# Level 16 of a chunked linear recurrence written in place, and the bare key as operand of level 1

### What does this kernel compute?

```python
b = jnp.cumsum(gi, axis=-2)
diff = b[:, :, :, None, :] - b[:, :, None, :, :]
decay = jnp.exp(jnp.where(causal, diff, -jnp.inf))
scores = jnp.einsum('bhtd,bhtsd,bhsd->bhts', qi, decay, ki)
o = jnp.einsum('bhts,bhse->bhte', scores, vi) + \
    jnp.einsum('bhtd,bhde->bhte', qi * jnp.exp(b), state)
```

### Which lines change?

MERGED loses level 16, so that level joins 64 and 32: four products of 16x16 for each head, written in place, instead of one 128x64 product and one predicated copy for each unit. At level 1, where the left run is the key's own token, the key itself is the stationary operand; the subtraction covers only the right tokens, and one exponential and one multiplication are left out.

```diff
-MERGED = LEVELS[1][2:]
+MERGED = LEVELS[1][3:]
...
-            parts[0][0:64, 64:128] = 1.0
-            parts[0][0:32, 32:64] = 1.0
-            parts[0][64:96, 96:128] = 1.0
+            for r in [r for r in LEVELS[1] if r not in MERGED]:
+                for s in range(0, P, 2 * r):
+                    parts[0][s:s + r, s + r:s + 2 * r] = 1.0
...
-                        eng.activation(ev[:, :, 0, :], xv[:, :, 0, :], ACT.Exp, scale=-1.0)
+                        if r > 1:
+                            eng.activation(ev[:, :, 0, :], xv[:, :, 0, :], ACT.Exp, scale=-1.0)
...
+                    if r == 1:
+                        eng.tensor_tensor(x[:, :, 1], bv[:, :, 1], bv[:, :, 0], ALU.subtract).then_inc(decay_ready.sem, 1)
+                        return
...
                     for half, src in enumerate((kk, q)):
+                        if r == 1 and half == 0:
+                            continue
...
-                            mm = eng.matmul(bank[:, col:col + w // 2], m,
+                            mm = eng.matmul(bank[:, col:col + w // 2],
+                                            m if r > 1 else kk[:, i * T1 + tk:i * T1 + tk + w],
                                             m.rearrange("p (g two r) -> p g two r", two=2, r=r)[:, :, 1, :],
                                             start=True, stop=True)
```

### Where does the old version spend its time?

How to read it: one execution, slowest core, us unless ns; L and a number is a source line. 1 busy time by engine, 2 the same in 40 slices (tenths; PEclk the granted TensorE clock), 3 DMA queues, 4 the chain that set the end, 5 groups by cost and what they waited for, 6 DMA issues and landing times.

```text
span 3581.9 us, 55266 instructions
## 1 busy us (share of the span) xinstructions
PE 3458.1 (97%) x20526; PEld 3022.5 (84%) x20526; DVE 1705.4 (48%) x2666; ACT 1178.9 (33%) x1908; POOL 1340.0 (37%) x530
## 2 busy tenths in 40 slices
PE   7998999989989999999999989999999989999999
PEld 6988999989989999888877768887888867788887
DVE  5475534544755345532546654245424545634241
ACT  2464323224643233222235432122222223432122
POOL 3212443423124444344432224444444434244443
PEclk9999999999999999999999989999999999999999
DMA  3212233322122323232322113333333323133333
GB/s 106 72 43 59 82 94 88 94 65 68 40 59 88 94 83 99 76 101 86 100 77 59 54 56 95 96 94 94 88 99 93 95 82 94 48 94 94 94 94 94
DMA packets 570035, 294.79 MB, mean 82 GB/s; under 512 B 10663, under 2 KB 568358, under 8 KB 569782
## 3 DMA queue, kind: packets, MB, share of 16 engines
q1 hardware_dynamic: 568724, 291.36, 27.9%
q0 software_dynamic: 768, 1.11, 0.1%
q10 hardware_dynamic: 418, 0.62, 0.0%
HBM read 290.96 MB, written 2.10 MB: 82 GB/s over the span
## 4 chain that ended last, share of the span: by engine, by line
PE 55%; issue 32%; POOL 8%; DVE 3%; ACT 1%; POOLq 0%; DMA 0%; SPq 0%; ACTq 0%; DVEq 0%
PE big L2029 46%; POOL wlow L712 8%; PE big L2433 3%; PE big L2070 2%; PE misc L2083 1%; DVE mix_lev L1565 0%; PE misc L2482 0%; PE misc L2094 0%; PE misc L2120 0%; PE misc L2201 0%; DVE fresh L1541 0%; PE big L2516 0%; ACT whigh L726 0%; DMA load_xin<-in_x 0%; PE misc L2134 0%
## 5 line engine op out<-in xcount | busy, mean ns | idle before, releaser
L712 POOL TENSOR_TENSOR wlow<-raw,whigh 128x1024 fp32r<-128x1024 f32 (+1 forms) x508 | 1329.8, 2618 | 2210.1 <-ACT whigh L726 2210.1
L726 ACT CAST whigh<-raw 128x1024 fp32r<-128x1024 f32 (+1 forms) x508 | 563.7, 1110 | 2021.3 <-PE big L2029 1905.7
L2029 PE MATMUL big<-xhigh,whigh 128*128 128x512 f32 (+1 forms) x1744 | 550.5, 352 | 0.0
L2029 PE MATMUL big<-xlow,whigh 128*128 128x512 f32 (+1 forms) x1744 | 545.3, 349 | 0.0
L2029 PE MATMUL big<-xhigh,wlow 128*128 128x512 f32 (+1 forms) x1744 | 542.7, 347 | 0.0
L2029 PE MATMUL big<-ffn_x2l,whigh 128*128 128x264 f32 (+1 forms) x2016 | 539.7, 322 | 0.0
L2029 PE MATMUL big<-ffn_x2h,whigh 128*128 128x264 f32 (+1 forms) x2016 | 537.0, 320 | 2.1 <-DVE ffn_zg L1477 2.1
L2029 PE MATMUL big<-ffn_x2h,wlow 128*128 128x264 f32 (+1 forms) x2016 | 538.4, 321 | 0.0
L2029 PE MATMUL big<-ffn_hidl,whigh 128*128 128x264 f32 (+1 forms) x1408 | 421.4, 340 | 0.0
L2029 PE MATMUL big<-ffn_hidh,wlow 128*128 128x264 f32 (+1 forms) x1408 | 420.9, 339 | 0.0
L2029 PE MATMUL big<-ffn_hidh,whigh 128*128 128x264 f32 (+1 forms) x1408 | 419.1, 338 | 0.0
(11 more groups left out here) (402 smaller groups left out, 4026.4 us busy)
## 6 DMA issues: line engine op xcount, KB each, us to landing
raw<-in_ffn_w_gate_up SPq DMA_DIRECT2D x176, 512.0 KB, 3.7
raw<-in_ffn_w_down SPq DMA_DIRECT2D x96, 704.0 KB, 4.5
raw<-in_ffn_w_up SPq DMA_DIRECT2D x88, 512.0 KB, 3.7
raw<-in_w_in SPq DMA_DIRECT2D x52, 512.0 KB, 3.7
raw<-in_gmlp_w_in SPq DMA_DIRECT2D x32, 512.0 KB, 3.9
raw<-in_attn_w_in SPq DMA_DIRECT2D x24, 512.0 KB, 3.6
raw<-in_w_out SPq DMA_DIRECT2D x16, 512.0 KB, 3.6
raw<-in_gmlp_w_out SPq DMA_DIRECT2D x16, 512.0 KB, 3.6
```

Source lines behind the costliest of these rows:

```text
L712: eng.tensor_tensor(wlow[:, at0:at0 + n], raw[:, at0:at0 + n], whigh[:, at0:at0 + n].bitcast(F32), ALU.subtract).then_inc(slab_split, 1)
L726: eng.copy(whigh[:, at0:at0 + w], raw[:, at0:at0 + w]).then_inc(high_rounded, 1)
L2029: mm = eng.matmul(wide(big, slot, T)[:, c:c + n], w[:, (s * KC + k) * P:(s * KC + k + 1) * P], x[:, (x0 + k) * width + c:(x0 + k) * width ...
```

### How fast was the old version?

| | before |
|---|---|
| median of 3 runs (range) | 3581.43 us (3579.23 to 3594.86) |
| the profiled execution's own time | 3583.7 us |
| its span in the trace | 3581.9 us |
| TensorE matmul busy, share of the span | 3458.1 us, 97% |
| VectorE / ScalarE / GpSimd busy | 48% / 33% / 37% |
| TensorE busy, unit loop, 930 to 955 us | 24.42 of 25.00 us |
| VectorE busy, same stretch | 21.25 of 25.00 us |
| TensorE busy, end of the loop, 980 to 1003 us | 19.25 of 23.00 us |

### What did the forecast say?

The prediction took TensorE to bound the kernel in the unit loop. Added TensorE instructions, about +10 us, minus 2.5 us of shortened waits gave +7 us, or 3588 us, with a range of 3578 to 3597 us.

### Faster or slower?

The edit hardly moved the run time (-0.32%).

| | before | after |
|---|---|---|
| median of 18 runs each (range) | 3584.99 us (3579.23 to 3595.49) | 3572.65 us (3570.27 to 3578.06) |
| ratio after / before, 95% interval | | 0.9968 (0.9961 to 0.9975) |
| the profiled execution's own time | 3583.7 us | 3575.74 us |
| its span in the trace | 3581.9 us | 3573.9 us |
| TensorE matmul busy, whole span | 3458.1 us | 3457.2 us |

By the medians the change made the kernel 12.3 us faster; by the ratio it is 0.32%, and its interval leaves out 1. The forecast was +7 us.

A forecast was written before the change was run, and what follows sets the result against it.

The forecast's parts named there:

- The price of a 16x16 product: TensorE, in-place levels: eight added small products for each head at 60 to 75 ns each; 8 to 12 us net over 32 heads.
- The removed 128x64 product: TensorE, merged levels: two instructions fewer for each head at 116 ns each, saving 0.23 us.
- TensorE bounds, VectorE nearly keeps up: Unit loop: TensorE busy 24.42 of 25 us, VectorE 21.25; VectorE and ScalarE savings count only where TensorE waits for them.
- What the waits give back: TensorE's waits for selected scores (5.5 us in one layer) and last levels (0.6) shrink, returning 2 to 3 us over both layers.
- What level 1 takes off VectorE's round: Each unit: VectorE loses one product of 0.28 us and half a subtraction; ScalarE loses one exponential, given no time.
- The way to a faster kernel that the prediction named: Small products cost 30 ns or less each, and shorter VectorE work starts TensorE's units earlier; ending near 3576 us.

### Why was the prediction wrong?

The kernel became 12.3 us faster; the forecast was 7 us slower, with a range that began 5 us above the measured time. That the change stayed within 0.5% of the kernel before, which had been given 0.89, came of terms that were wrong in sign and size, so it is luck.

**The main cause of the outcome.** It lies in the loops over the units of the two mixer layers, which shrank by 12.7 us in the traces. VectorE, with its waits for ScalarE, set the pace there from the middle of a layer's loop on, and the change gave these two less to do for each unit, while the small products that were to cost TensorE 8 to 12 us cost it nothing on balance. Counted on TensorE, about 6 us are its own instructions (one head's scores take 0.19 us less, with 32 heads in all) and 6.8 us are its waits. This count is not what each would bring alone. Over four units of layer 1, all at full clock, the change gave 2.74 us (from 49.66 to 46.92 us, and the same within 0.04 us in layer 0). VectorE's and ScalarE's shorter work with TensorE's old instructions gave 1.84 us of it, and TensorE's shorter instructions with VectorE's and ScalarE's old work gave 0.07 us. Over both whole loops in single traces the two gave 9.2 and 3.8 us, in part by the clock.

**Which part of the change brings it.** The level-1 part (the key as operand) gives most of the fall in waits: added to level 16 in place, it cut TensorE's idle time over six units from 6.51 to 3.42 us; alone on the kernel before it cut it from 5.65 to 2.47 us. Level 16 in place, alone, cut none of it: idle time rose from 5.65 to 6.51 us while busy time fell by 2.25 us. Over the four units at full clock the key alone gave 1.75 us and level 16 alone 0.70.

**The price of a 16x16 product: this term failed, and it turned the sign.** The prediction divided the 0.45 us that six in-place instructions of levels 64 and 32 took and priced each small one at 60 to 75 ns, which made 8 to 12 us net over 32 heads. Measured, eight cost 0.04 us, some 5 ns each: fourteen in-place instructions take 0.49 us. A kernel with every 16x16 product issued twice took 0.53 us for twenty-two and timed like the change (0.9967 of before). The mean over six was not a marginal price: most of the 0.45 us is there whether six or twenty-two instructions stand in the row. The Trainium skill, on the page "TensorE: Matmul & The Clock Gate", section "Packing small matmuls — row/col tiling", says that matmuls placed in different 32x32 tiles of the array, by rows or by columns, run concurrently; for tiles in different rows it draws the starts about 4 ns apart. The 5 ns here are of that size. The four products of a head use all the rows and write to partitions 0, 32, 64 and 96 onward, but no run here placed them in one strip of columns, so that this is the reason was not shown.

**The removed 128x64 product: right.** 0.23 us for its two instructions were forecast for each head; the merged levels went from 1.16 to 0.94 us. So the TensorE term should have read -0.19 us for each head, -6 us, where it read +8 to +12.

**TensorE bounds, VectorE nearly keeps up: wrong from the middle of the loop on.** The prediction compared busy times, 24.42 and 21.25 of 25 us, and took the difference as VectorE's slack. It isn't slack: most of the rest of VectorE's time goes into waits for ScalarE. In the round of 25.04 us shown below VectorE is idle for 3.77 us, and 3.1 us of them are such waits. These rows are VectorE's timeline of the kernel before, first instruction of the selections of units 4, 5 and 6:

```profile
948.54 0.41 DVE L1594 TENSOR_TENSOR mix_psel<-misc,tab_level_masks 128x256 f32<-128x256 f32 x1
...
963.02 0.42 DVE L1594 TENSOR_TENSOR mix_psel<-misc,tab_level_masks 128x256 f32<-128x256 f32 x1
...
973.58 0.41 DVE L1594 TENSOR_TENSOR mix_psel<-misc,tab_level_masks 128x256 f32<-128x256 f32 x1
```

Two units take 25.04 us, and none of the three waits for TensorE. These rows are TensorE's, the first products of the scores of units 4 and 6 and the wait between them:

```profile
944.07 0.39 PE L2190 MATMUL misc<-mix_q,mix_kk 128*128 128x128 f32 x2
...
948.72 0.41 PE L2222 MATMUL misc<-squares_sb,mix_v 128*128 128x128 f32 x2 [0.58 <-issue]
...
968.37 0.39 PE L2190 MATMUL misc<-mix_q,mix_kk 128*128 128x128 f32 x2
```

TensorE's own two units take 24.30 us start to start, of which 0.58 us is a wait, so 23.7 us. VectorE is the slower by 1.3 us for every two units. Two experiments agree: one predicated copy of 0.36 us more in each unit made four units 1.34 us longer, and TensorE's shorter instructions alone left the round at 25.02 us. In the first units it is still VectorE that waits (2.87 us before the selection of unit 2); from unit 4 on it is TensorE. The Trainium skill ("Perfetto Trace Analysis", section "Identifying the Most-Contended Engine") ranks VectorE and ScalarE by occupancy; for TensorE it takes the share of peak work done and the busy share of the weight loads. Here the loads are busy 23.39 us of the 25, VectorE 21.25, so by these two the rule names TensorE, and the length of the rounds names VectorE; the measurement decides. In the kernel after, the rows are:

```profile
943.27 0.42 DVE L1600 TENSOR_TENSOR mix_psel<-misc,tab_level_masks 128x256 f32<-128x256 f32 x1 [0.21 <-PE misc L2207]
...
956.96 0.42 DVE L1600 TENSOR_TENSOR mix_psel<-misc,tab_level_masks 128x256 f32<-128x256 f32 x1
966.67 0.42 DVE L1600 TENSOR_TENSOR mix_psel<-misc,tab_level_masks 128x256 f32<-128x256 f32 x1
```

TensorE's rows for the same two units are:

```profile
939.53 0.39 PE L2196 MATMUL misc<-mix_q,mix_kk 128*128 128x128 f32 x2
...
962.42 0.39 PE L2196 MATMUL misc<-mix_q,mix_kk 128*128 128x128 f32 x2
```

The round is 23.40 us, against TensorE's 22.9. The two now nearly match, and here TensorE's shorter instructions are worth something: 0.90 us over the four units, against 0.07 on top of the old VectorE work.

**What the waits give back: right in kind, too small.** The prediction gave 2 to 3 us, from the waits that name a VectorE product or copy. It left out the row "issue" (9.2 us in the kernel before, over both layers), and that for the carried state (4.2 us). Measured: 6.8 us, of which 2.7 and 1.1 from these two rows.

**What level 1 takes off VectorE's round: undersized.** The prediction priced one product of 0.28 us and half a subtraction on VectorE. It named the exponential left out on ScalarE but gave it no time. Before, the last product of a unit waited for ScalarE; these are rows of VectorE's timeline, before and then after:

```profile
952.98 0.42 DVE L1557 TENSOR_TENSOR mix_qdec<-mix_q,fresh 128x256 f32<-128x256 f32 x1
953.83 0.43 DVE L1557 TENSOR_TENSOR mix_kdec<-mix_kk,fresh 128x256 f32<-128x256 f32 x1 [0.43 <-ACT fresh L902]
```

```profile
947.25 0.43 DVE L1561 TENSOR_TENSOR mix_qdec<-mix_q,fresh 128x256 f32<-128x256 f32 x1 [0.27 <-ACT fresh L898]
947.76 0.43 DVE L1561 TENSOR_TENSOR mix_kdec<-mix_kk,fresh 128x256 f32<-128x256 f32 x1
```

The two starts were 0.85 us apart and are 0.51 us apart. With level 1 alone changed, the round of two units fell by 1.42 us, 0.7 us for each unit.

**The way to a faster kernel that the prediction named** was the right one: small products at 30 ns or less, and units that start earlier. Its time, 3576 us, was still 3 us too high, by both sizes above, and it lay outside the forecast's own range of 3578 to 3597 us.

**What stays open.** The times alone don't split the gain: with VectorE's and ScalarE's work put back the kernel took 0.9977 of before (0.9968 to 0.9986), with TensorE's work put back 0.9966 (0.9953 to 0.9979), and the two gains add up to more than the whole. In both traces some 4 us of it lie in code that is the same. How much of the whole is TensorE's and how much VectorE's therefore rests on the traces of single executions. The granted clock of 117 runs narrows it: within one kernel the time rises by about 2.4 us for each 0.001 that the mean clock is lower. An estimate from a straight line through these runs, read at a clock of 0.985 and good to about 1 us, puts the kernel before at 3584.2 and 3583.8 us in its two sets of runs and the change 10.5 us under it. With only TensorE's part the kernel is 5.1 us under, with only VectorE's and ScalarE's 9.7, with level 16 alone 4.9, with the key alone 5.7, and with one predicated copy more 2.2 us above. So the two halves of the change add up (10.6 of 10.5 us), and the two engines' parts overlap. Whether a kernel itself changes how long the clock is low is not shown.

### What carries over to other kernels?

Price added instructions by a marginal: compare two groups of different counts, not the mean of one, above all for small products. Judge whether an engine has slack by the period of its round, start to start over the same work, and look whether it ever waits for the engine that you hold to be the slower; busy time leaves out its waits for a third engine. A small saving on the engine with the longer round is worth more than a listing of direct waits says, and one on the other engine turns into waits (here 0.07 us left over four units, until the longer round was shortened too).

### What did the runs show of the hardware that was not expected?

- Eight float32 instructions of 128x16 weights and 16 columns cost 0.04 us among others of their kind, at full clock; ten of 128x128 weights and 64 columns cost 1.16 us.
- The same instructions outside the two loops took 3341.0 us in the trace of before, 3345.7 in that of the change and 3336.8 with VectorE's work put back. The records of the granted clock show 0.5 there for 82.0, 92.3 and 75.1 us (105.9, 116.2 and 102.5 us of the whole execution). So the time at low clock moves this program by several microseconds, which is the size of the effect under study.
- The records of the granted clock come about 10 us behind the instructions. In the trace of before, the pairs of one projection start 0.44 us apart from 989.84 to 992.92 us and 0.24 to 0.25 us apart on both sides, while the record of 0.5 runs from 1000.1 to 1003.5 us. In two other places the slow pairs end at 279.7 and 761.1 us and the records at 290.1 and 771.4. A window's granted clock is to be read with this shift.
